# Six reorderings in a two-block transformer kernel: loads of modulation steps, gate scans, the split of merged sums, units ahead of transposes and scores, and the order of squares

**Trace summary.** The page is one execution under the profiler, slowest core; times in us unless marked ns, Lnnn a source line. Parts: engine busy times, 40 slices in busy tenths (PEclk is TensorE's granted clock), DMA queues, the critical chain, the costliest instruction groups (busy, mean ns, idle before and its releaser), DMA issues.

```text
span 2386.0 us, 41482 instructions
## 1 busy us (share of the span) xinstructions
PE 2260.9 (95%) x14956; PEld 1946.2 (82%) x14956; DVE 1202.2 (50%) x2183; ACT 1117.9 (47%) x2323; POOL 724.1 (30%) x563
## 2 busy tenths in 40 slices
PE   7989998988999899999999999999989989999998
PEld 4868898767889798878878669888768989787998
DVE  3764344575345645551243665364365563437673
ACT  3564454455445534442363663232333564647553
POOL 2504454322455322112222002222212224321443
PEclk9999999999999999999999999999999999999999
DMA  8667866556876432212222112322223335222554
GB/s 301 220 227 246 285 194 204 185 187 237 290 241 186 122 98 71 71 58 92 86 74 80 36 36 89 97 70 90 88 71 102 102 101 172 89 80 71 160 164 136
DMA packets 159783, 328.51 MB, mean 138 GB/s; under 512 B 17696, under 2 KB 21024, under 8 KB 159520
## 3 DMA queue, kind: packets, MB, share of 16 engines
q1 hardware_dynamic: 159504, 325.80, 42.8%
q0 software_dynamic: 144, 0.85, 0.1%
HBM read 325.53 MB, written 1.05 MB: 137 GB/s over the span
## 4 chain that ended last, share of the span: by engine, by line
PE 64%; issue 18%; POOL 7%; DVE 4%; ACT 3%; DMA 2%; SPq 1%; POOLq 0%; DVEq 0%; ACTq 0%
PE PS L1763 13%; PE PS L1764 13%; PE PS L1765 13%; POOL WL L1680 6%; PE PS L1808 4%; PE PS L1810 4%; PE PS L1809 4%; PE PS L669 2%; PE PS L689 2%; DMA RAW<-stream 1%; POOL AR L1700 1%; DMA WORK<-mods 1%; PE PS L703 1%; PE PS L704 1%; PE PS L705 1%
## 5 line engine op out<-in xcount | busy, mean ns | idle before, releaser
L1680 POOL TENSOR_TENSOR WL<-RAW,WH 128x512 fp32r<-128x512 f32 x468 | 648.9, 1388 | 1590.2 <-ACT WH L2070 1437.2
L1763 PE MATMUL PS<-AR,WH 128*128 128x256 f32 (+1 forms) x2632 | 861.9, 327 | 13.2 <-DVE AR L1545 7.8
L1764 PE MATMUL PS<-AR,WH 128*128 128x256 f32 (+1 forms) x2632 | 845.8, 321 | 0.0
L1765 PE MATMUL PS<-AR,WL 128*128 128x256 f32 (+1 forms) x2632 | 845.4, 321 | 0.0
L2070 ACT ACTIVATE WH<-RAW 128x512 fp32r<-128x512 f32 x908 | 536.9, 627 | 452.1 <-DMA RAW<-stream 250.2
L2328 DVE TENSOR_TENSOR WL<-RAW,WH 128x512 fp32r<-128x512 f32 x468 | 405.6, 867 | 584.7 <-ACT WH L2070 582.8
L1763 PEld LDWEIGHTS PS<-AR,WH 128*128 128x128 f32 x2632 | 497.8, 189 | 86.2 <-issue 36.0
L1764 PEld LDWEIGHTS PS<-AR,WH 128*128 128x128 f32 x2632 | 498.2, 189 | 41.6 <-issue 2.4
L1765 PEld LDWEIGHTS PS<-AR,WL 128*128 128x128 f32 x2632 | 497.7, 189 | 40.3
L1808 PE MATMUL PS<-WH,AR 128*128 128x256 f32 x768 | 219.8, 286 | 0.0
L1810 PE MATMUL PS<-WH,AR 128*128 128x256 f32 x768 | 216.7, 282 | 0.0
(11 more groups left out here) (301 smaller groups left out, 2907.1 us busy)
## 6 DMA issues: line engine op xcount, KB each, us to landing
RAW<-stream SPq DMA_DIRECT2D x936, 256.0 KB, 3.1
WORK<-mods SPq DMA_DIRECT2D x144, 512.0 KB, 6.5
C<-consts SPq DMA_DIRECT2D x1, 1088.0 KB, 7.4
XX<-xT SPq DMA_DIRECT2D x1, 1024.0 KB, 9.7
XX<-ctxT SPq DMA_DIRECT2D x1, 1024.0 KB, 5.8
outT<-XX SPq DMA_DIRECT2D x1, 1024.0 KB, 4.8
C<-consts POOLq DMA_DIRECT2D x1, 832.0 KB, 7.6
WORK<-lam SPq DMA_DIRECT2D x1, 256.0 KB, 8.2
```

The costliest lines, as they stand in the source:

```text
L1680: pool.tensor_tensor(WL[:, u % 4, cut, :], RAW[:, (2 * u + 1) % 4, :, :], WH[:, u % 4, cut, :].bitcast(f32), ALU.subtract).then_inc(lo_don ...
L1763: pe.matmul(out, WH[:, u % 4, k, :], moving[:, 0, k, :], start=(k == 0), stop=False)
L1764: pe.matmul(out, WH[:, u % 4, k, :], moving[:, 1, k, :], start=False, stop=False)
L1765: last = pe.matmul(out, WL[:, u % 4, k, :], moving[:, 0, k, :], start=False, stop=(k == KC - 1))
```

**Starting point.**

| what | value |
|---|---|
| time, median of 3 (lowest to highest) | 2381.47 us (2374.49 to 2384.41) |
| profiled execution: time; span | 2387.81 us; 2386.0 us |
| TensorE matmul busy | 2260.9 us, 95% of the span |
| TensorE weight load busy | 1946.2 us, 82% |
| VectorE busy | 1202.2 us, 50% |
| ScalarE busy | 1117.9 us, 47% |
| GpSimd busy | 724.1 us, 30% |
| DMA, mean rate | 138 GB/s |
| mean granted clock of TensorE | 0.978 of full speed |

**Reference program.**

```python
def first_block(x, c, ln1, ln2, w_mod, b_mod, w_in, ..., w_o, w_gate, w_up, w_down):
    for l in range(DEPTH):
        mod = silu(c) @ w_mod[l] + b_mod[l]
        sh1, sc1, g1, sh2, sc2, g2 = split(mod, 6)
        h = _rms(x, ln1[l]) * (1 + sc1) + sh1
        x = x + g1 * _mixing(h, w_in[l], ..., w_o[l], cos, sin)
        h = _rms(x, ln2[l]) * (1 + sc2) + sh2
        x = x + g2 * _swiglu(h, w_gate[l], w_up[l], w_down[l])
    return x

def hybrid_layer(x, ctx, ...):                    # second block
    h, hc = rmsnorm(x) * (1 + scale) + shift, rmsnorm(ctx) * (1 + scale_c) + shift_c
    aq, ak, av, ag, ao, az, bq, bk, bv, bz, cu, cz, mg = split_cols(h @ w_in)   # the same for hc
    # a: chunked recurrence, with gates from ag (scans along the tokens: cumulative sum, running maximum)
    y_a = rmsnorm(mlstm_mixer(aq, ak, av, ag)) * sigmoid(ao) * silu(az)
    # b: difference of two softmaxes, b_heads = 8
    y_b = rmsnorm(attend(rope(rmsnorm(bq)), rope(rmsnorm(bk)), bv, lam)) * silu(bz)
    y_c = fft2(cu).real * silu(cz)
    g_a, g_b, g_c = split(sigmoid(mg), 3)
    y = g_a * (y_a @ w_a_out) + g_b * (y_b @ w_b_out) + g_c * (y_c @ w_c_out)
    x = x + gate * (y @ w_out)                    # ctx likewise, except in the last layer
```

**Change tried.**

1. Modulation steps are loaded at other places of the queue: in the first block's second layer the steps that were put behind units 9 and 11 go behind 5 and 7, and the two that open that layer go behind the twelfth unit from the end of the layer before, not behind its last.
2. The gate scans, done by VectorE in front of units 1 and 2 of `aqk`, are spread over its units 1 to 5; the transposes of the gates come behind the first pair of `av`.
3. The split of the merged sums begins inside the third merge: seven of eight chunks go in front of the last unit's own work on ScalarE and VectorE, and the eighth behind it.
4. The first unit of the first merge is multiplied in front of the transposes of branch a's heads.
5. Three of the eight chunks of the first `bz` unit are multiplied in front of branch b's first scores, the other five behind them.
6. The sum of the squares of a chunk is added in front of the wait for the next chunk's unit, not behind that chunk's residual (three places).

```diff
             ff, spent = IN_UNITS + WO_UNITS, QK_STEPS + TURN_STEPS
             if v < IN_UNITS + 5:
-                return [x for x in range(NORM_STEPS if l else 0, QK_STEPS)
-                        if v == (2 * x + 5 if x < QK_STEPS - 2 else IN_UNITS + 3)]
+                places = (0, 0, 5, 7, 13, 15, IN_UNITS + 3, IN_UNITS + 3) if l else (
+                    5, 7, 9, 11, 13, 15, IN_UNITS + 3, IN_UNITS + 3)
+                return [x for x, at in enumerate(places) if v == at and at]
             if v == IN_UNITS + 5:
                 return list(range(QK_STEPS, spent + NORM_STEPS))
             behind = [x for x in range(spent + NORM_STEPS, LAYER_STEPS) if v == ff + 2 * (x - spent) - 1]
-            if l < DEPTH - 1 and v == PER - 1:
+            if l < DEPTH - 1 and v == PER - 12:
                 behind += [LAYER_STEPS + x for x in range(NORM_STEPS)]
             return behind
...
             b = st["aqk"]
             for x in range(8):
-                if x == 1:
-                    gates_summed()
-                if x == 2:
-                    gates_highest()
                 lo, scale = (0, float(P) ** -0.5) if x % 2 else (t0, 1.0)
                 dve.wait_ge(qk_hi, 8 * l + x + 1)
                 dve.scalar_tensor_tensor(QKL[:, x, lo:], PS[:, (b + x) % 4, 0:2 * T - lo], scale,
                                          QKH[:, x, lo:].bitcast(f32), ALU.mult,
                                          ALU.subtract).then_inc(bank_read[(b + x) % 4], 1)
                 next_low(b, 0, x)
+                gates(x)
...
+            def gates(x):
+
+                if x == 1:
+                    dve.wait_ge(gprep, l + 1)
+                    chain.wait()
+                    chain(dve.scalar_tensor_tensor(GF[0:4, :, :], GF[0:4, :, :], 0.0, CF[0:4, :, :], ALU.min,
+                                                   ALU.subtract))
+                    scan_forward(CF, GF, none, ALU.add)
+                if x == 2:
+                    scan_back(CF, GF, none, ALU.add)
+                if x == 3:
+                    chain.wait()
+                    chain(dve.tensor_tensor(GI[0:4, :, :], GI[0:4, :, :], CF[0:4, :, :], ALU.subtract))
+                    scan_forward(CM, GI, same, ALU.max)
+                if x == 4:
+                    scan_back(CM, GI, same, ALU.max)
+                if x == 5:
+                    chain.wait()
+                    chain(dve.tensor_tensor(TG[0:4, :, :], CF[0:4, :, :], CM[0:4, :, :], ALU.add))
+                    chain.wait()
+                    dve.tensor_scalar(CM[0:4, :, :], CM[0:4, :, :], -1.0, None, ALU.mult).then_inc(gdve, 1)
...
+            token_pair(st["av"], 0, 0, H2, 0, 4)
             pe.wait_ge(gdve, l + 1)
             pe.wait_ge(gexp, l + 1)
             for at, rows in ((0, GI), (32, TG)):
@@ -507,7 +503,8 @@
                         to = at + (4 * d + c) * 4
                         last = pe.transpose(PS[:, 7, to:to + 4], rows[0:4, d, c * P:(c + 1) * P], ident[0:4, 0:4])
             last.then_inc(gturn, 1)
-            tokens("av", 0)
+            for j in (2, 4, 6):
+                token_pair(st["av"], 0, j, H2, 0, 4)
...
             gate_unit(15)
+            pe.wait_ge(post_done, pairs_past(8, 2 * l, l))
+            feature_unit(st["amerge"], 0, 0, moving, n)
...
+            b = st["amerge"]
+            for j in range(1, 4):
+                if j % 2:
+                    feature_unit(b, 0, j, ymoving, n, (y_done, 3 * l * KC))
+                else:
+                    feature_unit(b, 0, j, moving, n)
+            merge(b + 4, 0, 12)
...
-            for j in range(4):
-                pe.wait_ge(bank_read[(st["bz"] + j) % 4], earlier(st["bz"] + j))
-            pe.wait_ge(p_done, 16 * (l + 1))
...
+            pe.wait_ge(prs, 8 * l + 8)
+            piece(0, 0, 3)
+            for j in range(4):
+                pe.wait_ge(bank_read[(st["bz"] + j) % 4], earlier(st["bz"] + j))
+            pe.wait_ge(p_done, 16 * (l + 1))
             score(0)
             score(1)
-            for x, part in pieces(-1, l):
-                piece(x, part)
+            piece(0, 3, KC)
...
-                looped(act, b, 16, 4, body)
+                if last is None:
+                    looped(act, b, 16, 4, body)
+                    return
+                looped(act, b, 12, 4, body)
+                for j in range(3):
+                    body(3, j)
+                for k in range(KC - 1):
+                    last(k)
+                body(3, 3)
+                last(KC - 1)
...
-            merge("cmerge", 2)
-            exponentials()
-            act.wait_ge(unit_done, st["out"])
-            for k in range(KC):
+            def acc_high(k):
+
                 act.wait_ge(acc_done, (2 * l + 1) * KC + k + 1 + BEGUN)
                 act.activation(H2[:, 0, k, t0:], ACC[:, k, t0:], ACT.Copy).then_inc(ahi, 1)
+
+            merge("cmerge", 2, acc_high)
+            exponentials()
...
-                looped(dve, b, 16, 4, body)
+                if last is None:
+                    looped(dve, b, 16, 4, body)
+                    return
+                looped(dve, b, 12, 4, body)
+                for j in range(3):
+                    body(3, j)
+                for k in range(KC - 1):
+                    last(k)
+                body(3, 3)
+                last(KC - 1)
...
-            merge("cmerge", 2)
-            for k in range(KC):
+            def acc_low(k):
+
                 dve.wait_ge(ahi, l * KC + k + 1)
                 dve.tensor_tensor(H2[:, 1, k, t0:], ACC[:, k, t0:], H2[:, 0, k, t0:].bitcast(f32),
                                   ALU.subtract).then_inc(a_done, 1)
+
+            merge("cmerge", 2, acc_low)
...
             def residual(i, j, squares=False):
+                bank, k = (b + j) % 4, 4 * i + j
+                if squares and k >= 2:
+                    squares_added(idx + 1, k - 1, SQ2[:, 0, :], SQ2[:, k - 1, :])
                 done(b, i, j)
-                bank = (b + j) % 4
                 for p in parts(l):
                     x = XX[:, bass.ds(4 * i + j, 1), p * T:(p + 1) * T]
                     ins = dve.scalar_tensor_tensor(x, PS[:, bank:bank + 1, p * T - t0:(p + 1) * T - t0],
                                                    M2[:, l, bass.ds(4 * i + (16 + j), 1), 1 - p], x, ALU.mult, ALU.add)
                 ins.then_inc(bank_read[bank], 1)
-                k = 4 * i + j
-                if squares and k >= 2:
-                    squares_added(idx + 1, k - 1, SQ2[:, 0, :], SQ2[:, k - 1, :])
                 next_low(b, i, j)
...
             for j in range(DOWN_UNITS):
                 k, bank = j // 3, j // 3 % 4
                 if j % 3 == 2:
+                    if k >= 2:
+                        squares_added(2 * l + 2, k - 1, sums[:, 0, :], sums[:, k - 1, :])
                     done(b3, 0, j)
                     dve.scalar_tensor_tensor(X[:, k, :], PS[:, bank, 0:T], M1[:, l, 40 + k:41 + k], X[:, k, :],
                                              ALU.mult, ALU.add).then_inc(bank_read[bank], 1)
-                    if k >= 2:
-                        squares_added(2 * l + 2, k - 1, sums[:, 0, :], sums[:, k - 1, :])
                 next_low(b3, 0, j)
```

More of the change, by code:

```diff
@@ L477, in layer @@
                       start=False, stop=True).then_inc(sum_done, 1)
[L479 to L482, removed]
             def filler():
@@ L591, in layer, with merge @@
                 pe.wait_ge(bank_read[u % 4], earlier(u) + 1)
-            def merge(name, branch):
-                b = st[name]
+            def merge(b, branch, count=16):
                 def pair(i, j):
@@ L600, in pair @@
                         feature_unit(b, i, j, moving, n)
-                looped(pe, b, 16, 4, pair)
-            merge("amerge", 0)
+                looped(pe, b, count, 4, pair)
+            b = st["amerge"]
[5 more added lines that the diff above has]
+            merge(b + 4, 0, 12)
             def query_sums(x):
@@ L691, in value, with piece @@
                 last.then_inc(pv2, 1)
-            def piece(x, part):
-                u, (begin, end) = st["bz"] + x, unit_cuts(l)[part]
-                if part == 0:
+            def piece(x, begin, end):
+                u = st["bz"] + x
+                if begin == 0:
                     for half in range(2):
@@ L730, in layer @@
                 for x, part in pieces(f, l):
-                    piece(x, part)
+                    piece(x, *unit_cuts(l)[part])
             value(len(steps) - 1)
@@ L737, in layer @@
                         head_turn(h)
-            merge("bmerge", 1)
+            merge(st["bmerge"], 1)
             for j in range(4):
@@ L763, in layer @@
             looped(pe, st["cz"], 8, 4, lambda i, j: feature_unit(st["cz"], i, j, moving, n))
-            merge("cmerge", 2)
+            merge(st["cmerge"], 2)
             looped(pe, st["out"], 8, 4, lambda i, j: feature_unit(st["out"], i, j, moving, n, (a_done, l * KC)))
@@ L869, in layer @@
                 next_high(b, 0, x)
```

(25 more changed lines are left out.)

**Outcome.** The kernel now needs 1.5% less time.

The changed kernel took 2347.17 us in the median of four runs (2342.93 to 2347.91), the kernel before beside it 2382.94 us. The ratio is 0.985, with an interval of 0.9829 to 0.9872: between 30.5 and 40.7 us less, 35.8 us by the medians. The profiled execution spans 2346.1 us, 39.9 us less than before.

A forecast was written before the change was run, and what follows sets the result against it. TensorE was taken to bound the kernel, busy 2260.9 of 2386.0 us. Six kinds of places summed to 29.5 us, with perhaps 4 us of clock offset by new waits; forecast 2352 us, between 2338 and 2369 us.

The forecast's parts named there:

- loads of steps, first block's second layer: First block's second layer: 5 us from the 8.6 us wait for sums of squares, 3 from a 3.9 us wait for loads.
- split of the sums: In front of the output projection, two layers: the 7.8 us TensorE waits for this split would shrink by 7 us.
- scans: Scans holding back weight splitting cost 4.9 us once; spread over five units they should hide, saving 4.5 us.
- unit ahead of the heads: Wait for the normed heads, 6.0 us: a whole matmul unit in front of it would save 5 us.
- part of a unit ahead of the scores: Wait before the first scores, 4.8 us: three eighths of a unit in front would save 2.5 us.
- order of squares: The new order of squares would save about half a microsecond at five boundaries, 2.5 us.
- The clock: Granted clock is low behind idle spells; fewer spells would give perhaps 4 us back.
- new waits: Waits newly arising with the change would take about as much as the clock's perhaps 4 us.
- opening steps ahead of the weights hold back the squares: First block's second layer: modulation loads ahead of the weights in the queue were thought to cause the 8.6 us wait.
- The down projection suffers: The down projection's loads would suffer something from the moved modulation loads; counted within the 5 and 3 us taken.
- What the forecast feared most: Four moved loads starve the down projection, 34 us of waits against some 20 won: 2395 us; slower had chance 0.04.
- missing filling at the scores: Chunks multiplied before the first scores are missing later as filling under the first softmax, so only 2.5 us was taken.

**Why the time came out inside the range, and which terms were off.**

The changed kernel took 2347.17 us against 2382.94 us, a ratio of 0.985 (0.9829 to 0.9872), where 2352 us and a range of 2338 to 2369 us were forecast. The main cause is the one that was named: TensorE bounds the kernel, and the change takes waits out of its program at several places. Its idle time fell from 125.1 to 95.7 us with the same 14956 matmuls. The forecast added 29.5 us of waits; 29.4 us went. That two numbers agree so well is partly luck, as its terms missed in both directions.

| place | forecast, us | stretch before → after, us | longer when put back alone, us |
|---|---|---|---|
| loads of steps, first block's second layer | 8 (5 + 3) | 98.75 → 85.50, less 2.0 in the down projection | 8.8 net; only the two later loads put back: 9.6 |
| split of the sums | 7 | 50.17 → 44.48 and 35.45 → 32.71 | 8.4 |
| scans | 4.5 | 100.49 → 92.06 | 6.0, with 1.21 us of vector work not put back |
| unit ahead of the heads | 5 | last layer 97.95 → 95.23 | 2.9; first layer nothing |
| part of a unit ahead of the scores | 2.5 | 46.92 → 43.27 and 70.05 → 68.40 | 5.3, or 6.8 against runs at full clock |
| order of squares | 2.5 | 10.74 → 9.94 at the one border that repeats | 0.8 there; in the total not to be told from nothing, nor from 2.5 |

- **The clock was the term that was mis-sized.** The forecast gave it 4 us and let new waits eat as much. It gave 10.5 us: the busy time of the same matmuls fell from 2260.9 to 2250.4 us. Behind a wait of TensorE the granted clock can fall to half, 1.2 instead of 2.4 GHz. With the split of the sums put back alone, the clock was 0.50 from 1688 to 1691 us, right behind a wait of 4.2 us, and 1.00 before and after; the stretch became 5.6 us longer. With both units that were moved ahead put back, a wait of 2.4 us for the first scores in front of one of 2.0 us that all kernels have came with a clock of 0.93 and 3.6 to 5.1 us. The size of the term is loose: with any one part put back the busy time was 2240.9 to 2249.6 us, below the changed kernel's, though five of those six kernels waited longer. The Trainium skill, in "TensorE: Matmul & The Clock Gate", section "Terms", counts the price of time at a reduced clock as that time times the missing share of the pulses. By that rule an estimate from the mean granted clocks is (1 - 0.978) × 2386.0 - (1 - 0.984) × 2346.1 = 15 us; the trace has 10.5 us, since part of the slow time lies in waits: of 105.6 us at half clock before and 74.5 us in the changed kernel TensorE was idle for 28.5 and 16.2 us.
- **Loads of the modulation steps: the sum was near, the split of it was not.** The forecast gave 5 us to the two opening steps, loaded earlier, for the wait of 8.6 us for the sums of squares, and 3 us to the two later ones. But the later two cost far more than 3 us: with only them put back, behind units 9 and 11, the stretch where that layer begins is 9.6 us longer. Putting the opening steps back as well makes 1.2 us more, less than the 2.5 us by which such stretches differ from trace to trace, and the down projection gives 0.7 back. Behind unit 9 a step is issued 0.9 us before TensorE wants it, and TensorE waits 4.9 us; behind unit 5 it is issued 20 us ahead. The forecast read two waits in a row as two prices. The second one ends when the step lands, whatever TensorE did before, so what is taken off the first can turn up in the second: with all loads put back the wait for the sums was 4.6 instead of 8.6 us, and the wait for the step 5.6 instead of 3.9 us. So 1.2 us is no price of the opening steps either. What they are worth once the later steps come in time stays open, as they were never put back alone.
- **That opening steps ahead of the weights hold back the squares was right as a mechanism.** With them behind the layer's last unit ScalarE idles 7.26 us for a weight, and the squares stand behind it in its program; eleven units earlier its longest idle time there is 1.8 us. The Trainium skill, in "DMA: Bandwidth & Descriptors", section "Two DMAs through the same engine are not ordered", says that descriptors of one queue on one DMA engine start in order; the trace agrees, with those 7.26 us behind four loads of 512 KB.
- **The down projection suffers, but little.** 69.78 us became 71.82 us, 2.0 us given back; the other kernels with the opening steps moved lose 0.7 to 1.7 us. What the forecast feared most, that the four moved loads starve the down projection and each cost a wait of 8.6 us, did not happen.
- **Order of squares: the term that nearly failed.** 2.5 us over five norms were forecast for adding a chunk's squares ahead of the wait for the next unit. With the old order put back the ratio was 0.9864 (0.9838 to 0.9889), not to be told from the changed kernel's, nor from a loss of 2.5 us; only the norm between the second block's layers shows a clean gain, 0.8 us. With the loads in their old places and the new order, the wait for the sums was 4.6 instead of 8.6 us, but that is not shown to be the order, as the loads landed sooner in that trace (a weight in 3.2 instead of 4.0 us), and the next wait takes part of it back.
- **Scans and split of the sums: right, and a little small**, as these terms held waits alone. With the scans put back in front of units 1 and 2, but a subtraction of 1.21 us behind the weight split that they delay and not in front of it, the wait for that split was 3.4 instead of 4.9 us, which ties it to that work.
- **Unit ahead of the heads: too large, as one wait made room for another.** 5 us were forecast for the two layers; the last one shows 2.9 us. In the first the wait for the heads fell from 1.7 to 0.5 us, but the merge unit that now comes right behind the transposes waits 0.9 us for a low part that VectorE hasn't made yet. The forecast allowed for such missing filling at the scores, and there the gain was larger than its 2.5 us.

What stays open: a spell of half clock comes behind some waits in one run and not in another. The first scores, with the wait of 2.0 us, took 43.27 us at 0.96 in the profile of the changed kernel and 41.8 us at 1.00 in five others with the same program there. So single stretches of one profile are good to the 1.5 us of such a spell, no better. The first layer's stretch with the heads went from 267.25 to 265.00 us with the change, and was 264.62 us with the units put back; the other kernels with the unit ahead have 265.0 to 266.5 us, so its 2.3 us are no gain that can be given to the unit.

**What to carry to other kernels.**

Where one engine bounds a kernel and its program is fixed, list its waits with what ended them, and put work that is ready in front of each: a unit of matmuls, part of one, or the other engines' work for all but the last chunk. Check what that work was hiding at its old place. Price a wait with the half clock behind it (here 4.2 us of waiting cost 5.6 us), and don't add up two waits in a row before checking what ends the second: if that is a load, move the load first. To attribute a gain of several parts, cut both traces at the same matmul and compare the stretches; here most repeat within 0.2 us in the second block and within 2.5 us in the first, where the totals are uncertain by 5 us.

**What the runs showed of the hardware that was not expected.**

- Short waits can be enough for the clock. With both units that were moved ahead put back, a wait of 2.4 us for the first scores of the last layer was followed by a granted clock of 0.50 (2109.5 to 2112.5 us), with 1.00 before it and behind. In the first layer a wait of 2.4 us, with one of 2.0 us close behind, came with 0.93 over 46.9 us in both kernels that have it; with the wait of 2.0 us alone five of six traces show 1.00.
- A modulation step, two loads of 512 KB, issued behind its unit in the queue 0.9 us before it was wanted, kept TensorE waiting for 4.9 us; the same step issued 20 us ahead left no wait, at the same traffic.
